# A second pair of PSUM banks for the first expert's second gate/up step, and shorter filler runs in routing

### What does this kernel compute?

```python
D_MODEL, SEQ, N_EXPERTS, TOP_K = 1024, 256, 8, 2
D_FF_EXPERT = 7 * D_MODEL // 2

def swiglu(x, w_gate, w_up, w_down):
    return (jax.nn.silu(x @ w_gate) * (x @ w_up)) @ w_down

def moe_swiglu(x, w_router, w_gate, w_up, w_down):
    b, s, d = x.shape
    xt = x.reshape(b * s, d)
    logits = (xt @ w_router).astype(jnp.float32)
    top_val, top_idx = lax.top_k(logits, TOP_K)
    top_w = jax.nn.softmax(top_val, axis=-1)
    gates = jnp.sum(jax.nn.one_hot(top_idx, N_EXPERTS, dtype=jnp.float32) * top_w[..., None], axis=1)
    y = jnp.zeros_like(xt)
    for e in range(N_EXPERTS):
        y = y + gates[:, e:e + 1] * swiglu(xt, w_gate[e], w_up[e], w_down[e])
    return y.reshape(b, s, d)
...
x = x + moe_swiglu(rms_norm(x, ln_ffn_o[j]), moe_router[j], moe_w_gate[j], moe_w_up[j], moe_w_down[j])
```

### What does the change do?

The first expert's second gate/up step writes banks 2 and 3, and the turn of step 0 is put between its second and third unit; ScalarE and VectorE follow the same order. The two filler runs in routing have five matmuls in place of eight. The comparisons with the two best experts are one VectorE instruction in place of four, in one array `one_ab`.

```diff
--- before.py
+++ after.py
@@ -227,8 +227,7 @@
         logits = r[:, 0:16].rearrange("p (t e) -> p t e", t=T)
         top_v = r[:, 16:32].rearrange("p (t e) -> p t e", t=T)
         top_f = r[:, 32:48].rearrange("p (t e) -> p t e", t=T)
-        one_a = r[:, 48:64].rearrange("p (t e) -> p t e", t=T)
-        one_b = r[:, 64:80].rearrange("p (t e) -> p t e", t=T)
+        one_ab = r[:, 48:80].rearrange("p (t c e) -> p t c e", t=T, c=2)
         gate = r[:, 80:96].rearrange("p (t e) -> p t e", t=T)
         mask = r[:, 96:112].rearrange("p (t e) -> p t e", t=T)
         place = r[:, 112:128].rearrange("p (t e) -> p t e", t=T)
@@ -637,10 +636,10 @@
                     act.copy(t_hi[:, 4 * i:4 * i + 4, 0:P],
                              banks[:, 2 + i, :].rearrange("p (k s) -> p k s", k=4)).then_inc(gath_hi, 1)
 
-            def silu(u):
+            def silu(u, bank=4):
 
                 act.wait_ge(used, u.count())
-                act.activation(act_g[:], banks[:, 4, :], ACT.Silu).then_inc(silu_done, 1)
+                act.activation(act_g[:], banks[:, bank, :], ACT.Silu).then_inc(silu_done, 1)
 
             def hid_t_hi(s, slot=0):
                 act.wait_ge(ht_mm, s + 1)
@@ -669,11 +668,19 @@
                 gather_hi(sweep * E)
                 for c in range(0 if sweep else 3, 4):
                     hi(unit_of(base, 0, c))
-                silu(unit_of(base, 0, 3))
+
                 hi(unit_of(base, 0, 4))
                 hi(unit_of(base, 0, 5))
+                silu(unit_of(base, 0, 3))
+                hi(unit_of(base, 0, 6))
+                hi(unit_of(base, 0, 7))
                 hid_t_hi(sweep * E * MOE_STEPS)
-                middle(0, 0, base, sweep)
+                hi(unit_of(base, 0, 8))
+                hi(unit_of(base, 0, 9))
+                silu(unit_of(base, 0, 7), 2)
+                hi(unit_of(base, 0, 10))
+                hi(unit_of(base, 0, 11))
+                hid_t_hi(sweep * E * MOE_STEPS + 1)
 
             def edge(e, base, sweep):
                 v = e + sweep * E
@@ -986,13 +993,11 @@
             dve.wait_ge(route_step, 3)
             dve.tensor_copy(top_f[:], top_i[:]).then_inc(route_step, 1)
             dve.wait_ge(route_step, 4)
-            experts = tab[:, C_IOTA:C_IOTA + E]
-            for t in range(T):
-                dve.tensor_scalar(one_a[:, t, :], experts, top_f[:, t, 0:1], None, ALU.is_equal)
-                last = dve.tensor_scalar(one_b[:, t, :], experts, top_f[:, t, 1:2], None, ALU.is_equal)
-            last.then_inc(route_step, 1)
+            experts = tab[:, C_IOTA:C_IOTA + E].unsqueeze(1).unsqueeze(1).broadcast_to([P, T, 2, E])
+            chosen = top_f[:, :, 0:2].unsqueeze(3).broadcast_to([P, T, 2, E])
+            dve.tensor_tensor(one_ab[:], chosen, experts, ALU.is_equal).then_inc(route_step, 1)
             dve.wait_ge(route_step, 5)
-            dve.tensor_tensor(mask[:], one_a[:], one_b[:], ALU.add).then_inc(route_v, 1)
+            dve.tensor_tensor(mask[:], one_ab[:, :, 0, :], one_ab[:, :, 1, :], ALU.add).then_inc(route_v, 1)
             xn_lo(1)
 
             dve.wait_ge(route_mm, 2)
@@ -1017,11 +1022,11 @@
             dve.tensor_tensor(top_w[:, :, 3], top_w[:, :, 1], top_w[:, :, 2], ALU.mult).then_inc(route_step, 1)
             dve.wait_ge(route_step, 10)
             for t in range(T):
-                last = dve.tensor_scalar(gate[:, t, :], one_a[:, t, :], top_w[:, t, 2:3], None, ALU.mult)
+                last = dve.tensor_scalar(gate[:, t, :], one_ab[:, t, 0, :], top_w[:, t, 2:3], None, ALU.mult)
             last.then_inc(route_step, 1)
             dve.wait_ge(route_step, 11)
             for t in range(T):
-                last = dve.scalar_tensor_tensor(out=gate[:, t, :], in0=one_b[:, t, :], scalar=top_w[:, t, 3:4],
+                last = dve.scalar_tensor_tensor(out=gate[:, t, :], in0=one_ab[:, t, 1, :], scalar=top_w[:, t, 3:4],
                                                 in1=gate[:, t, :], op0=ALU.mult, op1=ALU.add)
             last.then_inc(route_v, 1)
 
@@ -1032,9 +1037,9 @@
                                       banks[:, 2 + i, :].rearrange("p (k s) -> p k s", k=4),
                                       t_hi[:, 4 * i:4 * i + 4, 0:P].bitcast(F32), ALU.subtract).then_inc(gath_lo, 1)
 
-            def gated(s):
+            def gated(s, bank=5):
                 dve.wait_ge(silu_done, s + (FFN_STEPS + 1))
-                dve.tensor_tensor(hid[:], act_g[:], banks[:, 5, :], ALU.mult).then_inc(hid_done, 1)
+                dve.tensor_tensor(hid[:], act_g[:], banks[:, bank, :], ALU.mult).then_inc(hid_done, 1)
 
             def hid_t_lo(s, slot=0):
                 dve.wait_ge(h_hi_done, s + (FFN_STEPS + 1))
@@ -1075,11 +1080,18 @@
                     lo(Unit(U_MOE + 2))
                 for c in range(0 if sweep else 3, 4):
                     lo(unit_of(base, 0, c))
-                gated(sweep * E * MOE_STEPS)
                 lo(unit_of(base, 0, 4))
                 lo(unit_of(base, 0, 5))
+                gated(sweep * E * MOE_STEPS)
+                lo(unit_of(base, 0, 6))
+                lo(unit_of(base, 0, 7))
                 hid_t_lo(sweep * E * MOE_STEPS)
-                middle(0, 0, base, sweep)
+                lo(unit_of(base, 0, 8))
+                lo(unit_of(base, 0, 9))
+                gated(sweep * E * MOE_STEPS + 1, 3)
+                lo(unit_of(base, 0, 10))
+                lo(unit_of(base, 0, 11))
+                hid_t_lo(sweep * E * MOE_STEPS + 1)
 
             def edge(e, base, sweep):
                 v = e + sweep * E
@@ -1381,14 +1393,14 @@
                     last = pe.matmul(banks[:, 4 + t, 0:E], x_t[:, k, t * P:(t + 1) * P], router[:, k, :],
                                      start=(k == 0), stop=(k == KD - 1))
             last.then_inc(route_mm, 1)
-            keep_busy(7, 8)
+            keep_busy(7, 5)
             pe.wait_ge(route_v, 2)
             pe.matmul(banks[:, 6, 0:E], tri, mask[:, 0, :], start=True, stop=True)
             pe.matmul(banks[:, 6, E:2 * E], tri, mask[:, 1, :], start=True, stop=False)
             pe.matmul(banks[:, 6, E:2 * E], ones, mask[:, 0, :], start=False, stop=True)
             pe.matmul(banks[:, 6, 2 * E:3 * E], ones, mask[:, 0, :], start=True, stop=False)
             pe.matmul(banks[:, 6, 2 * E:3 * E], ones, mask[:, 1, :], start=False, stop=True).then_inc(route_mm, 1)
-            keep_busy(7, 8)
+            keep_busy(7, 5)
 
             def gather(v):
 
@@ -1402,9 +1414,11 @@
                     if k % 4 == 3:
                         last.then_inc(gath_mm, 1)
 
-            def gate_up(base, units, gathered=None):
+            def gate_up(base, units, gathered=None, bank=4, between=None):
 
                 for i in range(4):
+                    if between is not None and i == 2:
+                        turn_hid(between)
                     u = unit_of(base, *units[i])
                     if gathered is not None and i < 2:
                         pe.wait_ge(gath_lo, gathered * 2 + i + 1)
@@ -1412,7 +1426,7 @@
                     hi_w, lo_w = unit_parts(u, 4, HALF)
                     for k in range(4):
                         kk = 4 * (i % 2) + k
-                        last = three(banks[:, 4 + i // 2, :], t_hi[:, kk, 0:P], t_lo[:, kk, 0:P],
+                        last = three(banks[:, bank + i // 2, :], t_hi[:, kk, 0:P], t_lo[:, kk, 0:P],
                                      hi_w[:, k, :], lo_w[:, k, :], kk == 0, kk == KD - 1)
                     last.then_inc(used, 1)
 
@@ -1468,8 +1482,7 @@
                 pe.wait_ge(xn_lo_done, T)
                 gather(sweep * E)
                 gate_up(base, [(0, i, 0) for i in range(4)], sweep * E)
-                turn_hid(s)
-                gate_up(base, [(0, 4 + i, 0) for i in range(4)])
+                gate_up(base, [(0, 4 + i, 0) for i in range(4)], bank=2, between=s)
                 moe_down(base, [(0, 8 + i, 0) for i in range(2)], s, start=True)
                 turn_hid(s + 1)
```

### What did one profiled run look like?

How to read it: one execution, slowest core, us unless ns; L and a number is a source line. 1 busy time by engine, 2 the same in 40 slices (tenths; PEclk the granted TensorE clock), 3 DMA queues, 4 the chain that set the end, 5 groups by cost and what they waited for, 6 DMA issues and landing times.

```text
span 1511.7 us, 21352 instructions
## 1 busy us (share of the span) xinstructions
PE 1465.8 (97%) x7962; PEld 1253.9 (83%) x7962; DVE 1136.6 (75%) x825; ACT 958.5 (63%) x863; POOL 104.6 (7%) x80
## 2 busy tenths in 40 slices
PE   6989999999989899999999999999999999999996
PEld 5887999998987688888888888888888888888885
DVE  4474544556374588898898889889889889888986
ACT  5384443445374477777777777777777777777674
POOL 2140000000000000020011002002002000100000
PEclk9999999999999899999999999999999999999999
DMA  9413755555413299999999999999999999999992
GB/s 336 178 61 107 202 193 183 178 185 163 168 57 111 89 359 364 351 354 367 366 335 361 371 351 359 361 346 355 361 350 356 377 371 328 352 371 350 359 377 95
DMA packets 202922, 425.45 MB, mean 281 GB/s; under 512 B 7680, under 2 KB 52992, under 8 KB 202880
## 3 DMA queue, kind: packets, MB, share of 16 engines
q1 hardware_dynamic: 198160, 418.01, 77.1%
q10 hardware_dynamic: 4720, 6.87, 1.6%
HBM read 423.81 MB, written 1.05 MB: 281 GB/s over the span
## 4 chain that ended last, share of the span: by engine, by line
PE 92%; DVE 4%; ACT 2%; issue 1%; DMA 1%; DVEq 0%; SPq 0%; ACTq 0%
PE banks L1140 28%; PE banks L1142 28%; PE banks L1141 28%; PE banks L1400 2%; PE banks L1432 2%; PE banks L1298 1%; DVE w_lo L736 1%; DVE xn L749 1%; PE banks L1196 1%; DMA xres<-in_x 1%; PE banks L1155 0%; ACT arena L531 0%; PE banks L1455 0%; PE banks L1456 0%; DVE arena L877 0%
## 5 line engine op out<-in xcount | busy, mean ns | idle before, releaser
L736 DVE TENSOR_TENSOR w_lo<-raw,w_hi 128x2048 fp32r<-128x2048 f32 x397 | 905.7, 2289 | 233.6 <-ACT w_hi L417 232.6
L417 ACT CAST w_hi<-raw 128x2048 fp32r<-128x2048 f32 x397 | 758.4, 1911 | 268.1 <-PE banks L1142 264.1
L1140 PE MATMUL banks<-w_hi,t_hi 128*128 128x512 f32 (+2 forms) x1088 | 417.1, 383 | 4.6 <-DVE w_lo L736 2.7
L1142 PE MATMUL banks<-w_lo,t_hi 128*128 128x512 f32 (+2 forms) x1088 | 411.3, 378 | 0.0
L1141 PE MATMUL banks<-w_hi,t_lo 128*128 128x512 f32 (+2 forms) x1088 | 410.8, 378 | 0.0
L1140 PEld LDWEIGHTS banks<-w_hi,t_hi 128*128 128x128 f32 x1088 | 205.4, 189 | 41.7 <-DVE w_lo L736 3.0
L1142 PEld LDWEIGHTS banks<-w_lo,t_hi 128*128 128x128 f32 x1088 | 205.3, 189 | 39.0
L1141 PEld LDWEIGHTS banks<-w_hi,t_lo 128*128 128x128 f32 x1088 | 205.6, 189 | 36.5 <-issue 0.2
L1140 PE MATMUL banks<-w_hi,h_hi 128*128 128x512 f32 x536 | 209.4, 391 | 0.7 <-DVE w_lo L736 0.7
L1142 PE MATMUL banks<-w_lo,h_hi 128*128 128x512 f32 x536 | 209.3, 391 | 0.0
L1141 PE MATMUL banks<-w_hi,h_lo 128*128 128x512 f32 x536 | 208.7, 389 | 0.0
(11 more groups left out here) (191 smaller groups left out, 1033.9 us busy)
## 6 DMA issues: line engine op xcount, KB each, us to landing
raw<-in_moe_w_gate SPq DMA_DIRECT2D x112, 1024.0 KB, 6.4
raw<-in_moe_w_up SPq DMA_DIRECT2D x112, 1024.0 KB, 6.5
raw<-in_moe_w_down SPq DMA_DIRECT2D x112, 1024.0 KB, 6.7
raw<-in_na_w_qkv SPq DMA_DIRECT2D x12, 1024.0 KB, 5.1
raw<-in_ffn_w_gate SPq DMA_DIRECT2D x11, 1024.0 KB, 5.3
raw<-in_ffn_w_up SPq DMA_DIRECT2D x11, 1024.0 KB, 5.3
raw<-in_ffn_w_down SPq DMA_DIRECT2D x11, 1024.0 KB, 4.9
raw<-in_w_in_e SPq DMA_DIRECT2D x7, 1024.0 KB, 12.7
```

The lines of the kernel that those rows point to most:

```text
L417: act.copy(w_hi[:, u.part, 0:n], raw[:, u.raw, 0:n]).then_inc(hi_done, 1)
L736: dve.tensor_tensor(w_lo[:, u.part, 0:n], raw[:, u.raw, 0:n], w_hi[:, u.part, 0:n].bitcast(F32), ALU.subtract).then_inc(lo_done, 1)
L1140: pe.matmul(out, a_hi, b_hi, start=start, stop=False)
L1142: return pe.matmul(out, a_hi, b_lo, start=False, stop=stop)
```

### What were the times without the change?

| what | value |
|---|---|
| time, median of 3 runs | 1514.24 us (1513.38 to 1519.11) |
| the profiled execution's own time | 1513.52 us |
| its span | 1511.7 us |
| TensorE matmul, busy | 1465.8 us (97%) |
| VectorE, busy | 1136.6 us (75%) |
| ScalarE, busy | 958.5 us (63%) |
| chain that ended last | TensorE 92%, VectorE 4%, ScalarE 2% |
| copy of a unit to `w_hi` (ScalarE, L417) | 397 times, 1911 ns each |
| subtraction of a unit to `w_lo` (VectorE, L736) | 397 times, 2289 ns each |
| HBM traffic | 281 GB/s over the span |

### What was expected?

TensorE was taken to set the end in the expert stage. Seam waiting 4.4, half clock 2.3 and routing 0.6 summed to 7.3 us, from 1514.2 to 1506.9 us; predicted 1507.0 us, range 1503.5 to 1510.5.

### What happened to the run time?

The kernel needs nearly the same time, 0.19% less.

| | before | after |
|---|---|---|
| median | 1513.47 us (1511.75 to 1519.11, 21 runs) | 1510.47 us (1505.65 to 1513.07, 21 runs) |
| ratio | 1 | 0.9981, 95% interval 0.9975 to 0.9987 |
| profiled execution: time, span | 1513.52 us, 1511.7 us | 1510.45 us, 1508.7 us |

The change makes the kernel faster by 3.0 us, clear of noise. It lies at the upper edge of the range (1510.5 us) and well short of the forecast 7.3 us.

The account below looks back on a forecast made before the run.

Parts of the forecast that it names:

- What bounds the kernel: Expert stage: TensorE sets the end, with 92% of the span, so time taken off just ahead arrives nearly whole.
- The seam: Between the first two gate/up steps: 4.4 us of waiting go, and 2.3 us of half clock behind the gap.
- The filler runs: Routing: fewer fillers and an earlier mask give 0.9 us, the second run 0.3 us; half taken away, 0.6 us counted.
- The rival: Gather and first expert step at half clock for some 17 us, about 1516 us; slower by over 0.5% had 0.04.
- the halving of a 1.2 us gain: Routing: half the gain taken away because a shorter filler run may delay the clock's rise; 0.6 us counted.
- The single comparison: Routing: the mask comes some 0.3 us earlier, counted within the 0.9 us for the first filler run.

### Why was the prediction right on the seam and wrong on the fillers?

**Main cause of the measured outcome.** The change is two changes that pull apart: a new seam (the first expert's second gate/up step writes its own pair of PSUM banks, and the copies and subtractions of its first units come ahead of the activation of the step before) and shorter filler runs (five matmuls in place of eight, twice, in routing). The new seam alone took the kernel from 1513.39 to 1506.52 us (-6.9 us, ratio 0.9959). The shorter filler runs alone took it from 1513.46 to 1517.87 us (+4.4 us, ratio 1.0032), because TensorE then multiplies at half clock through the gather and the start of the first expert unit. Their sum, -2.5 us, is close to the -3.0 us of the whole change (0.9981, interval 0.9975 to 0.9987); by the ratios it would be 0.9991, which the intervals of the two parts (0.9948 to 0.9971 and 1.0019 to 1.0044) allow. Beside the seam alone on one chip the whole change was 3.8 us slower, so on top of the seam the short fillers and the single comparison cost about as much as the short fillers do without it.

**What bounds the kernel: right.** It was said that TensorE sets the end and that what it saves before the experts arrives there whole. The distance between the two profiled executions was 3.1 us after the second turn and 3.0 us at the end of the span, and with the seam alone the span of the profiled execution fell by 6.7 us, where its trace shows 6.9 us less on TensorE between the first unit and the second turn (28.1 against 35.0 us). Data was no limit in the changed kernel: the DMA share rose from 0.97 to 1.00 in the 529 to 552 us window, and TensorE stayed busy for all of it.

**The seam: right.** It was put at 4.4 us of waiting and 2.3 us of half clock behind the wait, together 6.7 us; 6.9 us were measured for both together. SiLU and product of step 0 read banks 4 and 5, while TensorE fills bank 2; before, the first matmul of step 1 waited for a weight copy and subtraction that ScalarE and VectorE had queued behind the activation. The two subtractions that TensorE needs first were reckoned to end 1.3 us before it came to them; in the trace of the changed kernel they ended at 521.75 and 524.47 us, 0.95 us before each was wanted. What the banks and what the new order give by themselves was not measured. The Trainium skill, in PSUM — Partial Sum Buffer, the summary of rules for kernel authors, says to give a matmul that runs during a read of PSUM a different bank, or at least a different quadrant. The trace agrees: SiLU and product read banks 4 and 5 at 522.89 and 524.39 us beside the matmuls of the new step, with no idle time at either turn, where 1.41 and 2.73 us stood around the first before.

**The filler runs: wrong, and this is the step that failed.** It was said that three fillers fewer start the mask matmuls 0.9 us earlier, that the second run gives 0.3 us, and that a later rise of the clock takes away half: a gain of 0.6 us. Measured by itself the step costs 4.4 us. The mask matmuls did start earlier, 6.33 us behind the first router matmul in place of 6.95 us, but they and all behind them then ran at half clock. In the trace of the changed kernel the half clock lasts from 496.1 to 513.0 us, against 498.0 to 501.4 us before; the gather takes 7.08 us in place of 3.70, the first six weight matmuls start 0.43 us apart and not 0.23 (about 1.3 us), and routing up to the gather takes 10.06 us in place of 9.52 with six fillers fewer. That is 0.5 + 3.4 + 1.3 = 5.2 us, against a gain of 0.6. What was taken for waiting time in routing was work on which the return of the clock hung: with the first filler run at eight again and nothing else put back, the low stretch of the profiled execution was 3.4 us long and the kernel took 1506.33 us. The error is in the pricing: a delay of the rise was seen, but weighed against the routing stretch alone, while the price of a late rise is paid by everything up to the next rise, here a gather of 32 small matmuls in which the clock stayed at half.

**The rival was the mechanism of the outcome, at about half its price.** The way to the other side was named, half clock through the gather and the first step for some 17 us, and priced at 1516 us, some 9 us above the forecast. It happened for 16.9 us, of which the kernel before had 3.4 us as well, and it cost about 5 us. In the sum it had no weight beyond the halving of a 1.2 us gain. A time of 1516 us would still lie within half a per cent of the kernel before, so the chances do not show how likely it was held to be.

**Where luck had a part.** The 1510.47 us lie 0.03 us inside the range, which ended at 1510.5 us. The forecast started from 1514.24 us, the median of three executions; 21 executions gave 1513.47 us. From the first figure the measured ratio of 0.9981 would have made 1511.4 us, outside the range.

**Which filler run.** With the new seam, eight fillers behind the router matmuls and five behind the mask matmuls gave 1506.33 us (ratio 0.9954, interval 0.9941 to 0.9968), five and then eight 1510.82 us (0.9977, interval 0.9963 to 0.9991), five and five 1510.32 us (0.9984, interval 0.9975 to 0.9992). So eight in the first run are enough to avoid the loss; eight in the second alone did not avoid it in four of seven executions. The length of the low stretch in the one profiled execution of each kernel goes with it: 3.4 us before the change, with the seam alone, and with eight and five; 17.0 us with five and eight, and with five and five without the seam. Whether the second can be short at no cost is suggested and not shown: eight and five (0.9954) and eight and eight (0.9963) can't be told apart.

**The single comparison: no effect seen.** It was counted as 0.3 us of an earlier mask. With the seam and eight and eight fillers the kernel took 1507.91 us with one comparison (0.9963, interval 0.9950 to 0.9977) and 1506.52 us with four (0.9959, interval 0.9948 to 0.9971), each beside the kernel before on its own chip. With the single comparison the comparison and the mask took 0.39 us on VectorE in place of 0.83 us, but they are not what the mask matmuls waited for: with one comparison and eight fillers ahead, the first of them came 6.96 us behind the first router matmul, against 6.95 us before the change.

**What stays open.** The clock's return differs between executions of one kernel. With the seam and eight and eight fillers, two executions of five took 1509.8 and 1509.9 us at a mean clock of 0.992, and the others 1506.4 to 1507.9 us at 0.994; in a profiled one of these the clock came back only at 507.8 us. Over all kernels with the new seam, 13 of 16 executions with eight fillers in the first run took 1508.2 us or less, and 6 of 39 with five (3 of the 7 with eight in the second run, 3 of the 32 with five in both). So the fillers shift how often an execution is fast; that the fast ones are those with an early return is likely and not shown, as one execution of each kernel was profiled. What property of the filler run does it, its length in time or the share of dense matmuls around it, was not isolated.

### What carries over to other kernels?

Filler matmuls that stand in front of a wait can be more than a cover for the wait: read the granted clock on both sides before cutting them, and price a cut by all that runs until the next rise, not by the idle time that it opens. Change a filler count by itself, apart from a seam; here a gain of 6.9 us hid a loss of 4.4 us. Where an activation stalls the first step of a pipeline, a free pair of banks and the order of later steps brought the whole wait back, and the half clock behind it too.

### What did the runs show of the hardware that was not expected?

The clock fell without any long gap. Before the change the longest idle time of TensorE ahead of the fall was 0.72 us; what ran were 32 router matmuls of 8 columns, at a busy share of 1.00, and the granted clock went to 0.50 at 498.0 us. So a busy share of 1.00 in the profile did not keep the clock up. In stretches of 0.2 us between 490 and 530 us the level was one of two, 0.50 and 1.00 of full (1.2 and 2.4 GHz), but for the stretches in which it changed; mean values such as 0.82 over 4 us are mixtures.

In the changed kernel a gather of 32 matmuls of 128 columns at half clock (7.08 us, busy 1.00) did not bring the clock back by itself; it returned after six further matmuls of 512 columns, at 513.0 us. TensorE had been busy without a pause for the whole 16.9 us at half clock. With eight fillers in each run and the same gather it returned 0.8 us into the gather in one execution, after 10.1 us. The Trainium skill, in TensorE: Matmul & The Clock Gate, under "What's actually happening", says that the throttled state is the default, that activity releases it, and that the moment of the release varies from run to run of one kernel. By that rule the same kernel should show more than one time, and the runs agree: the kernel before went from 1511.8 to 1515.2 us in 17 runs at mean clocks of 0.993 to 0.991, and the seam alone from 1505.0 to 1509.8 us at 0.996 to 0.992.
